# Second attention: the probabilities divided on VectorE in front of the transposes, in place of the denominators spread by TensorE

**Profiler page.** The page is one execution under the profiler, slowest core; times in us unless marked ns, Lnnn a source line. Parts: engine busy times, 40 slices in busy tenths (PEclk is TensorE's granted clock), DMA queues, the critical chain, the costliest instruction groups (busy, mean ns, idle before and its releaser), DMA issues.

```text
span 953.5 us, 12683 instructions
## 1 busy us (share of the span) xinstructions
PE 928.2 (97%) x5258; PEld 476.1 (50%) x5258; DVE 315.1 (33%) x744; ACT 217.2 (23%) x471; POOL 124.2 (13%) x123
## 2 busy tenths in 40 slices
PE   7999999989999999999999999999999999999998
PEld 3544444444555453333333333335588888755543
DVE  2321121345774462100110110037735533344422
ACT  2121121334554310010010010114202011632310
POOL 3222121000001201000000000023202122530000
PEclk9999999999999999999999999999999999999999
DMA  9927527306001628999999999971283103500002
GB/s 329 290 96 229 204 107 276 142 1 259 6 1 45 226 89 315 376 395 409 419 413 428 422 412 415 380 262 45 92 164 107 57 23 90 198 1 1 1 12 78
DMA packets 54233, 186.32 MB, mean 195 GB/s; under 512 B 13968, under 2 KB 14624, under 8 KB 47904
## 3 DMA queue, kind: packets, MB, share of 16 engines
q1 hardware_dynamic: 45776, 160.31, 45.1%
q0 software_dynamic: 4912, 18.36, 5.2%
q10 hardware_dynamic: 3488, 6.82, 1.9%
HBM read 168.70 MB, written 16.79 MB: 195 GB/s over the span
## 4 chain that ended last, share of the span: by engine, by line
PE 87%; DVE 4%; DMA 3%; ACT 2%; issue 1%; SPq 1%; POOL 1%; ACTq 0%; DVEq 0%; POOLq 0%
PE psum L1022 17%; PE psum L1197 13%; PE psum L824 12%; PE psum L1045 8%; PE psum L795 6%; PE psum L1209 6%; PE psum L922 6%; PE psum L871 4%; PE psum L883 2%; PE psum L900 2%; PE psum L1266 1%; PE psum L949 1%; PE psum L1139 1%; PE psum L1296 1%; PE psum L856 1%
## 5 line engine op out<-in xcount | busy, mean ns | idle before, releaser
L1022 PE MATMUL psum<-ring,buf_a 128*32 128x512 f32 x1536 | 167.5, 593 | 1.1 <-DVE buf_a L1940 1.1
L824 PE MATMUL psum<-ring,buf_b 128*128 128x512 f32 x288 | 130.5, 606 | 2.0 <-DMA ring<-in_da_w_in 2.0
L1022 PEld LDWEIGHTS psum<-ring,buf_a 128*32 128x32 f32 x1536 | 48.9, 110 | 110.2 <-issue 110.2
L824 PEld LDWEIGHTS psum<-ring,buf_b 128*128 128x128 f32 x288 | 54.1, 193 | 68.4 <-issue 65.9
L1045 PE MATMUL psum<-ring,buf_c 128*32 128x512 f32 x768 | 84.7, 593 | 0.0
L2288 POOL TENSOR_TENSOR qk_st<-qk_st,half 128x8 f32<-128x8 f32 x26 | 43.6, 1677 | 165.8 <-DVE qk_st L2020 68.6
L922 PE MATMUL psum<-ring,buf_b 128*128 128x512 f32 x128 | 59.8, 594 | 0.0
L1209 PE MATMUL psum<-ring,buf_b 128*128 128x512 f32 x128 | 56.2, 595 | 1.7 <-DVE buf_b L2258 1.5
L1962 DVE TENSOR_TENSOR buf_c<-buf_c,psum 128x512 f32<-128x512 f32 x12 | 13.1, 1092 | 121.6 <-PE psum L1022 61.6
L1045 PEld LDWEIGHTS psum<-ring,buf_c 128*32 128x32 f32 x768 | 23.8, 110 | 52.7 <-issue 52.7
L1940 DVE TENSOR_TENSOR buf_a<-psum,gain 128x512 f32<-128x512 f32 x24 | 15.5, 687 | 101.3 <-PE psum L795 101.3
(11 more groups left out here) (294 smaller groups left out, 1186.4 us busy)
## 6 DMA issues: line engine op xcount, KB each, us to landing
ring<-in_moe_w_gate SPq DMA_DIRECT2D x16, 2048.0 KB, 12.9
ring<-in_moe_w_up SPq DMA_DIRECT2D x16, 2048.0 KB, 12.9
ring<-in_moe_w_down SPq DMA_DIRECT2D x16, 2048.0 KB, 12.6
ring<-in_w_in SPq DMA_DIRECT2D x7, 2048.0 KB, 9.5
ring<-in_w_ada SPq DMA_DIRECT2D x6, 2048.0 KB, 8.1
ring<-in_da_w_in SPq DMA_DIRECT2D x5, 2048.0 KB, 20.3
y_d<-ring POOLq DMA_DIRECT2D x1, 5632.0 KB, 22.9
y_d<-buf_b ACTq DMA_DIRECT2D x11, 512.0 KB, 11.3
```

Of the source, the lines that this page charges most:

```text
L824: last = mm(buf("mm", n), hT[:, k, t * P:(t + 1) * P], slot(W_IN + c)[:, k, :], start=(k == 0), stop=(k == KD - 1))
L1022: last = mm(buf("mm", n)[rows, :], xgT[:, s % 4, k, rows], slot(moe_load(q, m, r))[:, k, :], start=(k == 0), stop=(k == KD - 1))
```

**Starting point.**

| what | us |
|---|---|
| median of 3 runs (lowest, highest) | 960.25 (955.51, 960.42) |
| the profiled execution | 955.6 |
| its span | 953.5 |
| TensorE matmuls busy in the span | 928.2 (97%) |
| VectorE busy in the span | 315.1 (33%) |
| 847 to 865 us: span, TensorE busy, VectorE busy, ScalarE busy | 18.00, 17.85, 7.46, 6.00 |
| 865 to 885 us: the same | 20.00, 19.59, 8.81, 8.30 |
| 885 to 904 us: the same | 19.00, 18.79, 7.33, 5.42 |
| one of the two gate operations of a chunk on VectorE (128x512) | 0.69 |

**Reference program.**

```python
s_loc = jnp.where(mask, s_loc + bias, NEG_INF)
p = jax.nn.softmax(jnp.concatenate([s_loc, s_ctx], axis=-1), axis=-1).astype(v.dtype)
o = (jnp.einsum('bhrqk,brkhd->brqhd', p[..., :n_loc], v_rows)
     + jnp.einsum('bhrqk,bkhd->brqhd', p[..., n_loc:], vc))
na_out = o * jax.nn.silu(nx_gate)
x_new = x + g_x * (jnp.concatenate([f_out, na_out], axis=-1) @ w_out)
```

**Modification.** For each pair VectorE takes the reciprocals of the two sums and multiplies the probabilities by them in place, one 128x512 operation for each head, and TensorE's transposes of the pair wait for that. The diagonals, TensorE's products with them and one of the two gate operations of each chunk are gone.

```diff
@@ mixer_steps(s)
-    for name, at in (("diag", 4), ("gate", 5)):
-        c, late = divmod(s - at, 4)
-        if 0 <= c < TT and late == 0:
-            todo.append((name, c))
+    if 1 <= s <= PAIRS:
+        todo.append(("p_scale", s - 1))
+    c, late = divmod(s - 5, 4)
+    if 0 <= c < TT and late == 0:
+        todo.append(("gate", c))
     if 1 <= s <= PAIRS:
         todo.append(("pT", s - 1))
@@ TensorE
                 elif name == "pT":
-                    drained(pe, "sc", turn["sc", "scores2", m])
+                    pe.wait_ge(p_scaled, m + 1)
...
-                elif name == "gate":
-                    n = turn["tp", "rden_T", m]
-                    pe.wait_ge(rden_ready, m + 1)
-                    claim(pe, "tp", n)
-                    for hh in range(2):
-                        last = mm(buf("tp", n)[hh * DH:(hh + 1) * DH, :], ones[:, 0:DH],
-                                  o_sb[:, hh * 512:(hh + 1) * 512], start=True, stop=True)
-                    fill(last, "tp", n)
@@ ScalarE
-                                            accum_out=rden[:, (m // 4) % 2, 2 * (m % 4) + hh:2 * (m % 4) + hh + 1])
+                                            accum_out=rden[:, m % 2, hh:hh + 1])
@@ VectorE
-                elif name == "diag":
-                    drained(dve, "sc", turn["sc", "scores2", 4 * m + 3])
-                    link(V.reciprocal(rden[:, m % 2, :], rden[:, m % 2, :]))
-                    if m > 0:
-                        dve.wait_ge(mix_ready, m)
-                    V.tensor_tensor(rden_diag, ident[:].unsqueeze(1).unsqueeze(1).to_broadcast([P, 2, 4, P]),
-                                    rden[:, m % 2, :].rearrange("p (g h) -> p h g", h=2).unsqueeze(3).to_broadcast([P, 2, 4, P]),
-                                    ALU.mult).then_inc(rden_ready, 1)
+                elif name == "p_scale":
+                    drained(dve, "sc", turn["sc", "scores2", m])
+                    link(V.reciprocal(rden[:, m % 2, 0:2], rden[:, m % 2, 0:2]))
+                    for hh in range(2):
+                        last = V.tensor_scalar(s_buf[:, m % 2, hh, :], s_buf[:, m % 2, hh, :],
+                                               rden[:, m % 2, hh:hh + 1], None, ALU.mult)
+                    last.then_inc(p_scaled, 1)
                 elif name == "gate":
...
-                    filled(dve, "tp", n)
-                    drain(V.tensor_tensor(scaled, back(buf("tp", n)), grid(ngT[:, :, :]), ALU.mult), "tp", n)
-                    drained(dve, "tp", n)
                     filled(dve, "mm", n_o)
-                    ins = V.tensor_tensor(grid(mixT[:, 4:8, :]), back(buf("mm", n_o)), scaled, ALU.mult)
+                    ins = V.tensor_tensor(grid(mixT[:, 4:8, :]), back(buf("mm", n_o)), grid(ngT[:, :, :]), ALU.mult)
```

More of the change, by code:

```diff
@@ L336, in build @@
     gate_diag = o_sb[:].rearrange("p (k n) -> p k n", k=KD)
-    rden_diag = o_sb[:].rearrange("p (h g n) -> p h g n", h=2, g=4)
     q2T = buf_c[:, 0:2048].rearrange("p (g n) -> p g n", g=4)
@@ L479, in build @@
                 book("mm", "o2", m // 4)
-            elif name == "gate":
-                book("tp", "rden_T", m)
     for t in range(TT):
@@ L595, in build @@
     neg_max = sem("neg_max")
-    rden_ready = sem("rden_ready")
+    p_scaled = sem("p_scaled")
     dft_ready = sem("dft_ready")
@@ L2239, in _ @@
                     add_out_f(turn["sc", "out_f", m], m)
-                elif name == "diag":
-                    drained(dve, "sc", turn["sc", "scores2", 4 * m + 3])
-                    link(V.reciprocal(rden[:, m % 2, :], rden[:, m % 2, :]))
-                    if m > 0:
-                        dve.wait_ge(mix_ready, m)
-                    V.tensor_tensor(rden_diag, ident[:].unsqueeze(1).unsqueeze(1).to_broadcast([P, 2, 4, P]),
-                                    rden[:, m % 2, :].rearrange("p (g h) -> p h g", h=2).unsqueeze(3).to_broadcast([P, 2, 4, P]),
-                                    ALU.mult).then_inc(rden_ready, 1)
+                elif name == "p_scale":
[5 more added lines that the diff above has]
+                    last.then_inc(p_scaled, 1)
                 elif name == "gate":
-                    n, n_o = turn["tp", "rden_T", m], turn["mm", "o2", m]
+                    n_o = turn["mm", "o2", m]
                     cols = slice(m * QC, (m + 1) * QC)
@@ L2252, in _ @@
                     back = lambda ap: ap.rearrange("p (f r w) -> p f r w", f=4, r=ROWS_G)[:, :, :, ::-1]
-                    scaled = o_sb[:, 0:512].rearrange("p (f r w) -> p f r w", f=4, r=ROWS_G)
-                    filled(dve, "tp", n)
-                    drain(V.tensor_tensor(scaled, back(buf("tp", n)), grid(ngT[:, :, :]), ALU.mult), "tp", n)
-                    drained(dve, "tp", n)
                     filled(dve, "mm", n_o)
-                    ins = V.tensor_tensor(grid(mixT[:, 4:8, :]), back(buf("mm", n_o)), scaled, ALU.mult)
+                    ins = V.tensor_tensor(grid(mixT[:, 4:8, :]), back(buf("mm", n_o)), grid(ngT[:, :, :]), ALU.mult)
                     ins.then_inc(mix_ready, 1)
```

**Forecast.** The prediction took TensorE to bound the stage, busy for 17.85 of 18.00 us. New waits of 13, 8.5 and 5 us, some 27, less 5 to 6 us saved, net about +21, gave 981 us, range 972 to 989.

**Effect.** Run time went up by 2.7%.

| | kernel before | kernel after |
|---|---|---|
| median us (lowest, highest) | 960.34 (955.51, 961.43), 4 runs | 982.39 (978.03, 986.28), 4 runs |
| the profiled execution, us | 955.6 | 986.28 |
| its span, us | 953.5 | 984.2 |

The ratio is 1.0269 (95% interval 1.0228 to 1.031): the kernel is slower by 2.7%. Of 30 later executions of the kernel before, 24 took 952.7 to 956.8 us at a mean granted clock of TensorE of 0.998 to 1.0, and six took 960.9 to 962.3 us at 0.994 to 0.996; three of the four in this table are about as long as those six, so the two medians stand only 22.1 us (2.3%) apart. The two profiled executions, 955.6 and 986.28 us, stand 30.7 us apart: one is as short as the shortest of its four, the other is the longest of its four.

A forecast was written before the change was run, and what follows sets the result against it.

The forecast's parts named there:

- The sum and the time: Whole kernel: some 27 us of new waits, 5 to 6 us saved, net about +21 us, 981 us predicted.
- The cost of a division: On VectorE: about 1.05 us, a reciprocal of 0.20 us and two 128x512 multiplies of 0.40 us each.
- Steps of attention alone: Steps 2, 5, 7, 9, 11, 13, 15: division behind the next maxima, TensorE stands about 1.9 us each, 13 us together.
- Steps with a large product: Four output-product steps and two of the Fourier branch: transposes start 1.4 us later in each, 8.5 us together.
- Steps 2, 3 and 4: Step 2 counted as attention alone, 1.9 us; steps 3 and 4, with Fourier merges behind ScalarE's copy, 2.5 us each.
- TensorE's clock: In the stage from 847 to 865 us the prediction called TensorE's clock full; it gave no term for a fall.
- What the removal gives: On TensorE: four products of 1.06 us, 0.69 us of a gate operation and some buffer waits gone, 5 to 6 us.
- VectorE's slack: VectorE has room on average, so only its new work's place in the order counts; diagonals leaving its slack bring nothing.
- The strongest way to the other side: VectorE divides while waiting for the next scores, no transpose waits: 5 us saved, 955 us; faster by over 0.5%: chance 0.03.

**Why the prediction was right, and what in it was mis-sized.**

The main cause of the slowdown is the place of the new divisions in VectorE's order of work. The change made TensorE's transposes wait for a division that VectorE reaches only behind the maxima of the next pair or behind the emptying of a large product. TensorE, which bounds this stage, stood for 29.8 us in the profile. With each division moved in front of the maxima (and the last one in front of an output product's add), and nothing else changed, that wait was 1.8 us and the kernel took 955.5 us, against 981.0 us for the kernel after and 954.4 us for the kernel before beside it: some 25 us of the cost hang on the order. With the divisions left in their place and their results written to a buffer that nobody reads, so that no transpose waits, it took 953.5 us.

Point by point:

- **The sum and the time.** The prediction was 981 us, by 27 us of new waits less 5 to 6 us of removed work, 21 us on top of the 960.3 us given for the kernel before. Measured were 982.4 us. The waits were 29.8 us in one profile and 27.4 in a second one of the same kernel. That the time came out within 2 us is in part luck: the 960.3 us were three executions of which two were long ones. The kernel before mostly takes 954.4 us, and against that the kernel after, at 981.0, is 26.5 us slower, 5 us more than the forecast net; the same 21 us on top of 954.4 would have said 975, still inside the range.
- **The cost of a division.** Estimated at 1.05 us, from a 128x1024 multiply of 0.75 us; measured 0.16 us for the reciprocals and 0.88 us for two multiplies, 1.08 us from first start to last end.
- **Steps of attention alone (no Fourier piece, no output product).** Forecast 1.9 us of wait in each; measured 1.72 us in six of seven (10.3 us). The reciprocals start together with the read of the last accumulator (both at 870.13), where the forecast put them behind it.
- **Steps with a large product, which VectorE empties in front of the division.** Forecast 1.4 us; measured 1.28 us in two and 1.41 us in four (8.2 us).
- **Steps 2, 3 and 4, the term that was mis-sized.** Forecast 1.9, 2.5 and 2.5 us, 6.9 in all; measured 2.98, 4.83 and 3.54 us, 11.35 in all, and 3.09, 3.44 and 2.44 in the second profile. One thing was not in the sum and one was in it too small. Not in it: GpSimd was at work beside VectorE, and a pair's two multiplies took 2.45 and 2.98 us in steps 2 and 3 in place of 0.88; with GpSimd's products cut to 8 columns they took 0.88 us again. Too small: in steps 3 and 4 the Fourier merges wait for a copy that ScalarE makes behind the exponentials of the new pair, so VectorE idles 2.3 us between the maxima and the merges, and the division comes last in a chain of maxima, exponentials, copy, merges. The prediction named that copy but estimated the wait at 2.5 us without working it out; the timeline of the kernel before gives 3.6, as shown below, and with short multiplies and the full clock step 3 waited 3.54.
- **TensorE's clock, not in the prediction.** The prediction took the full clock for granted. In the profile after, the granted clock was 0.76 from 825.6 to 851.4 us, and the eight transposes of a pair took 1.97 us in place of 1.09 in each of steps 2, 3 and 4; one output product, in step 10, took 8.25 us in place of 7.13. Worked out as a remainder: the stage grew by 29.6 us, and 29.8 us of waits less the 6.6 us by which the stage is shorter without divisions (108.28 against 114.90) are 23.2, which leaves about 6 us for the clock in this execution. In a second profile the stage took 137.97 us, 23.1 more than before, with 27.4 us of waits, which leaves about 2. With TensorE kept busy with useless transposes while it waited, the clock stayed at 1.00, the stage took 137.52 us, 6.9 less than in the first profile and 0.5 less than in the second, and the kernel took 976.7 us in place of 981.0. Estimated from these figures, the clock cost 6 to 7 us in the first profile and 0.5 to 2 in the second.
- **What the removal gives.** Forecast 5 to 6 us. With the divisions left out as well, the kernel took 948.4 us against 954.4, 5.9 us less by the medians (ratio 0.9922, interval 0.9892 to 0.9953).
- **VectorE's slack.** The prediction set the new work itself at nothing and only its waits at a price. Where nobody waited for it, it still cost 5.0 us (953.5 against 948.4 us without divisions): in steps 4 to 6, beside GpSimd or just behind it, the maxima come later, then the exponentials, and a Fourier product waits 2.80 us for them. In the kernel after this cost does not come on top: in its profile TensorE's other matmuls of the stage waited for 2.8 us in all, where they waited for 4.4 without divisions.

The chain of steps 3 and 4, read from the timeline of the kernel before in step 3 (the wait for the copy, the last merge, the transposes):

```profile
827.57 0.17 DVE L2189 COPY buf_d<-psum 128x4 f32<-128x4 f32 x1 [2.27 <-ACT ring L1633]
...
828.64 0.42 DVE L2193 TENSOR_TENSOR buf_d<-psum,ring 128x256 f32<-128x256 f32 x1
```

```profile
826.50 1.09 PE L795 MATMUL psum<-ident,s_buf 128*128 128x128 f32 x8
```

The merges end at 829.06 us; a division of 1.08 us behind them ends at 830.14, 3.6 us behind the 826.50 us at which the transposes started.

So the direction and the mechanism held, and the time came out close because errors met: the 960.3 us it was added to were some 6 us above what the kernel before mostly takes, the plain steps cost a little less than forecast and the removal gave a little more, while steps 2 to 4 and the clock cost more. The strongest way to the other side, VectorE running each division while it waits for the next scores, is what the reordered kernel does. It took 955.5 us, 1.1 us above the kernel before beside it (interval of the ratio 0.9958 to 1.0016), where the forecast for that case was 5 us below: the added work was priced at nothing. The program's order excluded the case, as the prediction said.

**What to carry to other kernels.**

Work moved to an engine with two thirds of its time free is not free if a busy engine waits for it: read from the timeline where it stands in the engine's order, what is ahead of it, and when its consumer would start. Put it where its input is ready and its consumer not yet due; here that place, in front of the next maxima, was worth 25 us of the 27 that the change had cost. Even there it was not free: 955.5 us against 948.4 without divisions. Then look at what runs on GpSimd in the same stretch, and at the bounding engine's clock, since its standing time may be paid twice.

**What the runs showed of the hardware that was not expected.**

**VectorE's multiplies wait for GpSimd.** Beside GpSimd's 128x512 products the same two multiplies, SBUF to SBUF, took 2.45 and 2.98 us in place of 0.88. Timeline of VectorE after, steps 1, 2, 3 and 4:

```profile
817.47 0.88 DVE L2234 TENSOR_SCALAR s_buf<-s_buf,rden 128x512 f32<-128x512 f32 x2
...
823.06 2.45 DVE L2234 TENSOR_SCALAR s_buf<-s_buf,rden 128x512 f32<-128x512 f32 x2
...
833.64 0.41 DVE L2180 TENSOR_TENSOR buf_d<-psum,ring 128x254 f32<-128x254 f32 x1
...
835.15 2.98 DVE L2234 TENSOR_SCALAR s_buf<-s_buf,rden 128x512 f32<-128x512 f32 x2
...
847.47 0.88 DVE L2234 TENSOR_SCALAR s_buf<-s_buf,rden 128x512 f32<-128x512 f32 x2
```

The operation with one input from PSUM at 833.64 took 0.41 us, as its like did in step 4 at 845.96, when GpSimd had ended; GpSimd was busy for all of 832 to 838 us. So it is not VectorE that is slow there but this kind of operation. The Trainium skill, "SBUF — State Buffer", section "SBUF: two separate sides", says that VectorE and GpSimd share a pair of SBUF ports that works as an exclusive lock: an operation of VectorE in a two-port mode, or with two inputs in SBUF beside a GpSimd one that reads SBUF, holds it or waits for it as a whole instruction. By that rule, the trace agrees: the multiplies stretched, and those that read PSUM did not. No row names the mode of these multiplies. The kernel before had paid once as well: 2.38 us for the first diagonals (two inputs in SBUF, beside GpSimd) where the later ones took 1.22 us.

**Standing can cost clock.** Windows of the kernel after:

```profile
826.00:832.00 6.00, 6.00 (x31) 4.86 (x30) 1.65 (x5) 1.85 (x5) 6.00 (x6) 0.57 0.24 85
832.00:838.00 6.00, 1.35 (x19) 0.99 (x18) 4.41 (x8) 1.46 (x5) 6.00 (x6) 1.00 0.00 1
838.00:852.00 14.00, 10.28 (x64) 8.26 (x64) 4.21 (x14) 4.48 (x9) 4.92 (x4) 0.76 0.00 0
852.00:888.00 36.00, 28.28 (x181) 16.74 (x180) 16.24 (x44) 11.34 (x28) 0.00 (x0) 1.00 0.00 1
```

Behind waits of 2.98 and 4.83 us the granted clock was 0.57 and 0.76, a mixture of the two levels, 1.2 and 2.4 GHz. From 852 to 888 us TensorE stood for nearly 8 of 36 us, in waits of 1.3 to 1.7 us, and kept 1.00; right behind that, from 888.73 to 898.50 us, it fell to 0.83. The second profile of the same kernel had the same waits there and kept 1.00 from 850 to 945 us. Where exactly it falls is not settled by these runs, and what it cost differed, by estimate 6 to 7 us in one execution and 0.5 to 2 in the other; that fits the kernel's spread of 8 us (978.03 to 986.28).
